# Two buffers for upper halves instead of three, and a sixth permanent place in the weights' ring

### What does this kernel compute?

```python
mod = (silu(c) @ w_ada + b_ada)                  # 6 vectors of 2048: w_ada 2048 x 12288
hn = rmsnorm(x, g_norm1) * (1 + sc1) + sh1
q, k, v, xl, gl = split(hn @ w_in)               # five times 1024 columns
attn = stick_breaking(q, k, v)                   # sample: also 8 pages of old keys and values
lru = rglru(causal_conv(xl)) * gelu(gl)
x = x + gt1 * (concat(attn, lru) @ w_out)        # 2048 x 2048
hn2 = rmsnorm(x, g_norm2) * (1 + sc2) + sh2
ug, uv = split(causal_conv(hn2 @ w_up))          # 2048 x 12288
x = x + gt2 * ((gelu(ug) * uv) @ w_down)         # 6144 x 2048
```

### Which lines change?

One buffer less for upper halves, one place more in the ring.

```diff
-H = 3
+H = 2
...
-FIXED = (0, 1, 2, 3, 4)
+FIXED = (0, 1, 2, 3, 4, 5)
```

### Where does the old version spend its time?

One profiled execution on the slowest core, in us unless ns is written; L12 is line 12 of the kernel. 1 busy time (PEld: TensorE's weight loads), 2 busy tenths in 40 slices (PEclk: granted clock), 3 DMA queues, 4 the chain that ended last, 5 costly groups with the idle time before them and its releaser, 6 DMA issues.

```text
span 1122.9 us, 15161 instructions; the slowest of 8 cores (1107.1 to 1122.9 us)
## 1 busy us (share of the span) xinstructions
PE 1006.1 (90%) x4960; PEld 637.3 (57%) x4960; DVE 782.6 (70%) x909; ACT 615.6 (55%) x680; POOL 186.9 (17%) x114
## 2 busy tenths in 40 slices
PE   3777898888789988989999997999999999999998
PEld 2333465565465655766676664666666665555554
DVE  1033346858576657656778778899999998887776
ACT  2312255545564132123743465898888888766664
POOL 0000000000001220010000010285757552100000
PEclk9868899989899988979999998999999999999999
DMA  8999996758457769558959999999999999999995
GB/s 280 341 344 335 327 346 216 222 189 279 153 193 260 237 239 324 193 187 295 311 209 332 343 343 316 332 348 349 328 347 346 331 346 345 330 342 347 337 335 200
DMA packets 47580, 330.57 MB, mean 294 GB/s; under 512 B 5656, under 2 KB 5912, under 8 KB 8976
## 3 DMA queue, kind: packets, MB, share of 16 engines
q1 hardware_dynamic: 43488, 316.90, 83.4%
q0 software_dynamic: 3440, 11.61, 3.1%
q10 hardware_dynamic: 576, 1.10, 0.3%
HBM read 328.17 MB, written 1.41 MB: 294 GB/s over the span
## 4 chain that ended last, share of the span: by engine, by line
PE 53%; DMA 29%; DVE 6%; issue 5%; ACT 5%; SPq 0%; POOL 0%; DVEq 0%; ACTq 0%; PEldq 0%; POOLq 0%
PE ps L757 19%; DMA raw<-w_down_t 10%; PE ps L761 10%; PE ps L773 9%; DMA raw<-w_in_t 8%; DMA raw<-w_ada_t 6%; PE ps L772 4%; DMA raw<-w_up_t 2%; PE ps L744 2%; DVE w_lo L1309 2%; PE ps L854 2%; DMA con<-consts 1%; ACT w_hi L1004 1%; PE ps L781 1%; PE ps L883 1%
## 5 line engine op out<-in xcount | busy, mean ns | idle before, releaser
L1309 DVE TENSOR_TENSOR w_lo<-raw,w_hi 128x2048 fp32r<-128x2048 f32 x200 | 455.7, 2288 | 98.0 <-ACT w_hi L1004 74.5
L1004 ACT ACTIVATE w_hi<-raw 128x2048 fp32r<-128x2048 f32 x200 | 382.2, 1913 | 186.9 <-DMA raw<-w_in_t 109.3
L757 PE MATMUL ps<-w_hi,hn 128*74 128x512 f32 x896 | 231.5, 401 | 7.1 <-DVE hn L1625 3.6
L757 PEld LDWEIGHTS ps<-w_hi,hn 128*74 128x74 f32 x896 | 128.1, 146 | 83.9 <-issue 12.4
L1718 POOL COPY upb<-fvec 128x8 f32<-128x8 f32 x24 | 133.4, 5566 | 106.1 <-DVE uc L1639 92.5
L773 PE MATMUL ps<-hn,w_hi 128*128 128x512 f32 x512 | 130.3, 409 | 0.0
L761 PE MATMUL ps<-w_lo,hn 128*74 128x512 f32 x448 | 123.3, 397 | 2.5 <-DVE w_lo L1309 2.5
L773 PEld LDWEIGHTS ps<-hn,w_hi 128*128 128x128 f32 x512 | 97.2, 193 | 38.5 <-issue 17.0
L757 PE MATMUL ps<-w_hi,gated 128*74 128x512 f32 x384 | 97.0, 394 | 0.3
L1281 DVE SCALAR_TENSOR_TENSOR junk<-raw,c_all 128x2048 bf16<-128x2048 f32 x32 | 73.3, 2292 | 24.7 <-DMA raw<-w_ada_cols 17.5
L761 PEld LDWEIGHTS ps<-w_lo,hn 128*74 128x74 f32 x448 | 64.1, 145 | 44.6 <-issue 8.1
(11 more groups left out here) (232 smaller groups left out, 924.6 us busy)
## 6 DMA issues: line engine op xcount, KB each, us to landing
raw<-w_up_t SPq DMA_DIRECT2D x96, 1024.0 KB, 19.4
raw<-w_ada_t SPq DMA_DIRECT2D x64, 1024.0 KB, 15.7
raw<-w_down_t SPq DMA_DIRECT2D x48, 1024.0 KB, 28.5
raw<-w_in_t SPq DMA_DIRECT2D x40, 1024.0 KB, 10.9
raw<-w_ada_cols SPq DMA_DIRECT2D x32, 1024.0 KB, 10.8
raw<-w_out_t SPq DMA_DIRECT2D x16, 1024.0 KB, 18.1
x<-x_t SPq DMA_DIRECT2D x4, 1040.0 KB, 14.6
c_all<-c_rows SPq DMA_DIRECT2D x1, 2048.0 KB, 19.9
```

What stands on the lines that cost most here:

```text
L757: pe.matmul(out, standing(kind, k, n), hi[:, j, :], start=begin and j == 0 and n == 0, stop=False)
L1004: act.activation(high_of(u)[:], raw[SLOT[u]][:], ACT.Copy).then_inc(sem("hi_made"), 1)
L1309: dve.tensor_tensor(w_lo[SLOT[u]][:], raw[SLOT[u]][:], high_of(u)[:], ALU.subtract).then_inc(sem("lo_made"), 1)
```

### How fast was the old version?

| what | before |
|---|---|
| median of 3 runs | 1127.61 us (1119.74 to 1135.36) |
| profiled execution, its own time | 1124.47 us |
| its span, slowest core | 1122.9 us (cores 1107.1 to 1122.9) |
| granted clock, cores | 0.951 to 0.960 |
| TensorE busy | 1006.1 us (90%) |
| VectorE busy | 782.6 us (70%) |
| ScalarE busy | 615.6 us (55%) |
| read from memory | 328.17 MB, 294 GB/s over the span |
| last chain | TensorE 53%, DMA 29%, VectorE 6%, issue 5%, ScalarE 5% |

### What happened to the run time?

Run time went up by 1.6%.

The changed kernel took 1147.22 us (median of 4 runs, 1139.17 to 1150.77) against 1127.63 us for the kernel before beside it (1119.74 to 1135.36): ratio 1.0165, 95% interval 1.0115 to 1.0215. It is slower, clear of the noise; whether by more than 2% the interval leaves open. I had forecast 1110 us in a range of 1085 to 1135.

The account below looks back on a forecast made before the run. Transfers were taken to set the pace from about 600 us, held back earlier by the ring. 1127.6 - 23 (sixth place) + 5 (late copies) gave about 1110 us, range 1085 to 1135.

Parts of the forecast that it names:

- From about 600 us the transfers set the pace.: Late stretch from about 600 us: transfers keep the DMA engines 99 to 100% busy at some 340 GB/s.
- The loop is 2.65 us a unit, so it is free.: Upper-half copies: copy, difference, lower products make 5.3 us for two units, under TensorE's 2.8 and a transfer's 3.1 us each.
- "A microsecond or so" for a group of four units, mostly absorbed, 5 us charged.: Copies pushed late by other ScalarE and VectorE work: 24 groups would be 24 us, transfers running ahead absorb most.
- The sixth place gives 23 us.: Weight ring, issuing one unit earlier: 20 us of TensorE idle time back, plus 3 us for one more unit fetched ahead.
- a third of TensorE's idle time between 100 and 500 us: TensorE idle 58 us together with the next stretch's 5; a third expected back, 20 us.
- The named way to the other side: Up-projection delays exceed the ring, DMA stops; 24 groups at 1.5 us, 36 us, give 1140 us; slower by over 2%: 0.12.

### Why was the prediction wrong?

The main cause: with two upper buffers in place of three, ScalarE may copy a unit only when the unit two before it is wholly finished. That closes a loop: copy, difference, lower products, next copy. In the up-projection taps and other small work fall into it, and rounds of 5.7 and 7.0 us take turns, 12.7 us for four units or 3.17 us a unit. That is more than TensorE's 2.84 us there before, and more than the 3.1 us of a 1 MB transfer at 340 GB/s. The up-projection went from 288.0 to 317.1 us (mean of the cores). With two buffers and the five places of before it took the same 317.0 us. A third buffer given back from the output projection on brought it from 317.1 to 292.6 us, level with the 292.5 us of the kernel before on that chip.

**From about 600 us the transfers set the pace.** Over the whole late stretch this was so before the change: the last copy began 0.1 us after the last landing. It was not so in the middle of the up-projection, where the chain of waits names TensorE alone, at 2.84 us a unit, and up to five landed units stood waiting. After the change it was wrong: with the DMA engines still 99% busy, at 332 GB/s against 340, the chain between 760 and 960 us holds no transfer, a transfer of `w_up` landed 7.5 us after its issue in place of 19.4, and the last copy began 13.2 us after the last landing. The step had to ask which of three nearly equal paces would be the slowest after the change.

**The loop is 2.65 us a unit, so it is free.** The loop was named rightly, its size was not. 5.3 us was the sum of three bars. The measured round in the down-projection has 0.10 us from the copy's end to the difference, 0.20 to the products and 0.10 to the next copy: 5.69 us, 2.85 a unit. That alone stays under a transfer. What broke it was the small work: a difference began 1.4 us after its copy was done, as VectorE was at the taps, and that round took 7.0 us. The Trainium skill, Perfetto Trace Analysis (Summary: the profiler window per engine type), says that the bars of VectorE and ScalarE leave out decoding, queues and the passing on of a semaphore. The 0.10 to 0.20 us between the bars agree with it.

**"A microsecond or so" for a group of four units, mostly absorbed, 5 us charged.** The group's share was nearly right: (317.1 - 288.0) / 24 = 1.2 us. The absorption was the failed step. Landed units hide a delay only while the transfers are the slower side. Before, they were: TensorE drew on five landed units until one was left, and the transfers went on. With the loop at 3.17 us a unit the transfers were the faster side. From the 25th unit on eight or nine landed units stood in a full ring, and every delay counted. What came back was only this full ring at the start of the down-projection, which then ran at the loop's 2.89 us a unit in place of 3.1: 9.5 us. The output projection, which the sum left out, lost another 5.8 us. So the charge was 29.1 - 9.5 + 5.8 = 25 us and not 5.

**The sixth place gives 23 us.** About 6 go with it, in one stretch, and even these are not shown to be its own. I took a third of TensorE's idle time between 100 and 500 us, but the first 358 us did not change (358.3 and 357.9 us). There the ring has other places besides the five permanent ones nearly all the time, and some of what stands idle has other causes: ScalarE waited 40.8 us for gate products of the RG-LRU between 166 and 358 us. The five are all there is only from shortly before v to the last v units, and v and the second k part are most of that. Four profiles with six places took 145.8, 151.8, 147.2 and 149.8 us for that stretch, four with five 156.0, 152.8, 154.5 and 154.5, so 148.7 against 154.5 in the mean. The granted clock went with it: between 360 and 500 us, mean of the cores, it was 0.98, 0.94, 0.97 and 0.97 with six and 0.92, 0.94, 0.92 and 0.91 with five, where 1.00 is 2.4 GHz and 0.50 is 1.2 GHz; in the last two some cores stood at 0.81 for 52 to 89 us of it. The two profiles at 0.94, one with six and one with five, differ by 1.0 us. Whether the place shortened the stretch and the clock followed, or the clock was higher in those executions for another reason, no run separates. In the whole time nothing of the place is seen: with six places up to the end of v and three buffers from the output projection on, the kernel took 0.999 of the time before (two executions against four, without an interval). Whether it is 6 rather than 3 or 9 stays open too, as cores of one execution differ by 10 us.

**The named way to the other side**, up-projection delays beyond what the ring absorbs, put at 36 us and a time of 1140, was what happened in the main: the ring filled, and the stage lost 29 us. The DMA engines did not stop, though; they went on at 332 GB/s, at the pace of the loop. It was given as the exception and a chance of 0.12 where it should have been weighed as a main case: between 700 and 900 us ScalarE was 12% and VectorE 4 to 5% idle, and the new dependence ran through both.

With the buffer released when its upper products and its difference are done, about a microsecond sooner, the same two buffers and six places took 0.9998 of the time before (0.9964 to 1.0032) and 292.0 us in the up-projection, 4 more than before and 25 less than with the late release. So most of the loss did not need two buffers as such: it needed a release that came after four products which do not read the buffer. The Trainium skill, Perfetto Trace Analysis (Optimization Strategy), says that the same gap repeated on an engine that should be saturated can mean that there are too few buffers, and to look for the dependence that can start sooner. Here ScalarE's gaps of 0.85 to 1.00 us before the copies of the down-projection were of this kind, though ScalarE was not the busiest engine, and a third buffer removed the loss and an earlier release most of it.

### What carries over to other kernels?

Before taking away a buffer, write down the loop that its reuse closes, with the hand-overs and the other work of each engine in it, and compare the time of a round with the pace of the stage. Here three bars came to 2.65 us a unit, the real loop to 3.17, and the stage had 3.1 to spend. A queue absorbs delays, not a slower pace. A DMA busy share of 99% does not say that transfers set the pace; see whether landed data waits to be used. See too what the last reader of the buffer is: releasing it there, and not at the end of the unit, was worth 25 of 29 us here. And look first for a gain from a ring's added place where the ring is at its shortest.

### What did the runs show that I had not expected?

- A stretch that is bound by a loop on the core repeats to a fraction of a microsecond: the up-projection with two buffers took 316.6 to 317.3 us on all 24 cores of three kernels, whether the core arrived at 664 or at 693 us. Where transfers bind part of it, it differs from execution to execution or chip to chip: 288.0 us for the kernel before in its first profile and 292.5 in one on another chip, with 340 and 337 GB/s between 700 and 900 us on the slowest core of each. Such a constancy can help to tell which kind of bound it is.
- On the chip of the last runs cores fell behind by pairs: in the run with the third buffer late, cores 0, 1, 4 and 5 had a mean granted clock of 0.82 to 0.83 between 165 and 360 us (0.81 for most of the time from 192 to 352 us) and took 203 to 205 us for the stretch from the first q product to v, and the other four 0.96 to 0.98 and 190 to 196 us. TensorE's work was the same on all. The slowest core's time holds such a loss whole, so kernels were compared by stretches on the mean core.
